# Last LayerNorm of an encoder layer: the bias of six tiles put into the output rows ahead, the scaled rows added by transfers

### What does this kernel compute?

```python
x = layer_norm(ALPHA * x + g1 * mix, ln1_g, ln1_b)
h = x * (1 + sc2) + sh2
y = hierarchical_moe(h, ...)                         # two experts per token
return layer_norm(ALPHA * x + g2 * y, ln2_g, ln2_b)  # (v - mean) * rstd * ln2_g + ln2_b
```

### Which lines change?

Tiles 4 to 9 get another last step. After the loop over experts SyncE writes the bias row into their 768 output rows, as six HBM-to-HBM transfers of 512 KB. When such a tile has its gain and its `f_rstd`, ScalarE multiplies it by `f_rstd` in place, two tiles behind its own statistics, and GpSimd issues a transfer that adds the tile to the output rows. TensorE's matmuls for tiles 8 and 9, the diagonals, the copies and the row of ones are gone, and so are VectorE's last steps for tiles 4 to 7.

```diff
-PE_TILES = (NT - 4, NT - 3)
+ADD_TILES = (4, 5, 6, 7, 8, 9)
...
 last_expert = sp.value_load(block_n[0:1, 2:3], min_val=NE - 1, max_val=MAXBLK - 1)
+for t in ADD_TILES:
+    q = 0 if t < SEQ_TILES[0][1] else 1
+    sp.dma_start(y_out[q][bass.ds((t - SEQ_TILES[q][0]) * P, P), :], bcast(ins["ln2_b"], D)).then_inc(S["bias_put"], 16)
 sp.wait_ge(S["x1_stored"], 16 * NT)
 sp.wait_ge(S["gu_used"], 4 * last_expert)
...
+def add_store(t):                                       # GpSimd
+    q = 0 if t < SEQ_TILES[0][1] else 1
+    pool.wait_ge(S["bias_put"], 16 * len(ADD_TILES))
+    pool.wait_ge(S["f_scaled"], ADD_TILES.index(t) + 1)
+    nc.gpsimd.dma_start(y_out[q][...], fin[t][:], accum_op=ALU.add).then_inc(S["f_added"], 16)
 for t in range(NT):
     ...
     nc.gpsimd.tensor_tensor(f_rstd[:, t:t + 1], f_varr[:, t:t + 1], half_neg[:], ALU.pow).then_inc(S["f_rstd_made"], 1)
+    if t - 2 in ADD_TILES:
+        add_store(t - 2)
...
-def f_copy(t):                                          # ScalarE
-    ...
 for t in range(NT):
     ...
-    if t >= 3 and t - 3 not in PE_TILES:
-        act.wait_ge(S["f_ready"], t - 2)
+    if t - 2 in ADD_TILES:
+        act.wait_ge(S["f_gained"], t - 1)
+        act.wait_ge(S["f_rstd_made"], t - 1)
+        nc.scalar.activation(fin[t - 2][:], fin[t - 2][:], ACT.Copy, scale=f_rstd[:, t - 2:t - 1]).then_inc(S["f_scaled"], 1)
+    if t >= 3 and t - 3 not in ADD_TILES:
+        act.wait_ge(S["f_ready"], ready_by(t - 3))
         f_store(t - 3)
-    if t - 1 in PE_TILES:
-        ...
-    if t - 2 in PE_TILES:
-        f_copy(t - 2)
...
-    if t >= 2 and t - 2 not in PE_TILES:                # VectorE
+    if t >= 2 and t - 2 not in ADD_TILES:
         f_scale(t - 2)
...
-for i, t in enumerate(PE_TILES):                        # TensorE
-    ...
-        mm(out, ones_row[:], ln2_b[0:1, n], start=True, stop=False)
-        mm(out, diag_r[:, i, :], fin[t][:, n], start=False, stop=True).then_inc(S["f_summed"], 1)
```

More of the change, by code:

```diff
@@ L335, in encoder @@
         diag = r.take("diag", [P, 2, NT, P])
-        diag_r = r.take("diag_r", [P, len(PE_TILES), P])
-        ones_row = r.take("ones_row", [1, P])
         assert r.at <= C0 + DN_SLOTS // 2 * 2 * D * 4
@@ L427, in encoder @@
             " y_idx y_scattered"
-            " last_loaded y_half y_summed f_gated f_taken f_stats f_rstd_made f_gained f_ready f_diag f_summed f_copied f_stored"
+            " last_loaded y_half y_summed f_gated f_taken f_stats f_rstd_made f_gained f_ready f_scaled bias_put f_added f_stored"
             " dve_steps pool_steps dve_carrier pool_carrier sp_carrier"
@@ L828, in _ @@
             pool.sem_inc(S["pool_carrier"], 1)
+            def add_store(t):
+                q = 0 if t < SEQ_TILES[0][1] else 1
+                pool.wait_ge(S["bias_put"], 16 * len(ADD_TILES))
+                pool.wait_ge(S["f_scaled"], ADD_TILES.index(t) + 1)
+                nc.gpsimd.dma_start(y_out[q][bass.ds((t - SEQ_TILES[q][0]) * P, P), :], fin[t][:], accum_op=ALU.add).then_inc(S["f_added"], 16)
             for t in range(NT):
@@ L1120, in f_store, with ready_by @@
                 nc.scalar.dma_start(y_out[q][bass.ds((t - SEQ_TILES[q][0]) * P, P), lo:hi], fin[t][:, lo:hi]).then_inc(S["f_stored"], 16)
-            def f_copy(t):
[L1123 to L1128, removed]
+            def ready_by(t):
+                return sum(u not in ADD_TILES for u in range(t + 1))
             for t in range(NT):
@@ L1134, in _ @@
                 nc.scalar.activation(squares[:], fin[t][:], ACT.Square, bias=f_mean[:, t:t + 1], accum_out=f_sqsum[:, t:t + 1]).then_inc(S["f_stats"], 1)
-                if t >= 3 and t - 3 not in PE_TILES:
-                    act.wait_ge(S["f_ready"], t - 2)
-                    f_store(t - 3)
-                if t - 1 in PE_TILES:
-                    act.wait_ge(S["f_rstd_made"], t)
-                    nc.scalar.activation(diag_r[:, PE_TILES.index(t - 1), :], ident[:], ACT.Copy, scale=f_rstd[:, t - 1:t]).then_inc(S["f_diag"], 1)
-                if t - 2 in PE_TILES:
-                    f_copy(t - 2)
-            act.wait_ge(S["f_ready"], NT - 1 - len(PE_TILES))
+                if t - 2 in ADD_TILES:
[4 more added lines that the diff above has]
+                    act.wait_ge(S["f_ready"], ready_by(t - 3))
+                    f_store(t - 3)
+            act.wait_ge(S["f_ready"], ready_by(NT - 2))
             f_store(NT - 2)
             for b in range(2):
-                act.wait_ge(S["f_ready"], NT - len(PE_TILES) + b)
+                act.wait_ge(S["f_ready"], ready_by(NT - 2) + 1 + b)
                 f_store(NT - 1, 512 * b, 512 * (b + 1))
-            act.wait_ge(S["f_stored"], 16 * (NT + 1))
+            act.wait_ge(S["f_stored"], 16 * (NT + 1 - len(ADD_TILES)))
+            act.wait_ge(S["f_added"], 16 * len(ADD_TILES))
         @block.vector
@@ L1634, in _ @@
             nv.tensor_scalar(row_sel[:], iota_t[:, 0:P], last_f[:, 0:1], None, ALU.is_equal).then_inc(S["list_dve"], 1)
-            st.done(nv.tensor_scalar(ones_row[:], iota_t[0:1, 0:P], 0.0, None, ALU.is_ge))
             st.done(nv.tensor_scalar(col_sel[:], iota_t[:, 0:2 * NT], last_f[:, 1:2], None, ALU.is_equal))
@@ L2151, in _ @@
                     mm(ps[bank + b][:], onehot[:, t, :], last_l[:, n], start=False, stop=True).then_inc(S["y_summed"], 1)
-            for i, t in enumerate(PE_TILES):
[L2153 to L2156, removed]
-                    mm(out, ones_row[:], ln2_b[0:1, n], start=True, stop=False)
-                    mm(out, diag_r[:, i, :], fin[t][:, n], start=False, stop=True).then_inc(S["f_summed"], 1)
 INPUTS = ["x_prompt", "x_sample", "c_prompt", "c_sample", "w_ada", "b_ada", "w_in", "v_norm_g", "v_norm_b",
```

### What did one profiled run look like?

One profiled execution on the slowest core, in us unless ns is written; L12 is line 12 of the kernel. 1 busy time (PEld: TensorE's weight loads), 2 busy tenths in 40 slices (PEclk: granted clock), 3 DMA queues, 4 the chain that ended last, 5 costly groups with the idle time before them and its releaser, 6 DMA issues.

```text
span 1245.0 us, 25374 instructions
## 1 busy us (share of the span) xinstructions
PE 1218.4 (98%) x7509; PEld 1002.6 (81%) x7510; DVE 904.6 (73%) x1138; ACT 614.2 (49%) x681; POOL 221.7 (18%) x282
## 2 busy tenths in 40 slices
PE   7999999999999999999999999999999999999897
PEld 7889999998888856888888888888888888888653
DVE  3555445577999888947886566645889988998497
ACT  3331101141223235646875475635777877787533
POOL 0042320000111102311212112111122221222122
PEclk9999999999999999999999999999999999999998
DMA  9953410046333578758997676956999999997994
GB/s 307 313 168 108 133 52 18 17 150 192 116 126 137 216 310 318 285 222 337 380 406 295 263 289 253 341 196 235 379 402 404 394 399 396 394 399 300 336 414 179
DMA packets 122712, 329.23 MB, mean 264 GB/s; under 512 B 12888, under 2 KB 44704, under 8 KB 122660
## 3 DMA queue, kind: packets, MB, share of 16 engines
q1 hardware_dynamic: 107700, 288.08, 62.0%
q0 software_dynamic: 13088, 34.13, 7.7%
q10 hardware_dynamic: 1872, 6.29, 1.3%
HBM read 296.97 MB, written 39.39 MB: 270 GB/s over the span
## 4 chain that ended last, share of the span: by engine, by line
PE 75%; DVE 11%; DMA 4%; issue 3%; SPq 2%; POOL 2%; ACT 2%; DVEq 0%; POOLq 0%; ACTq 0%
PE bank L1693 18%; PE bank L1695 18%; PE bank L1694 18%; PE bank L1706 4%; PE bank L1708 3%; PE bank L1707 3%; PE bank L2032 3%; DMA y<-y_rows 2%; POOL rstd L763 2%; PE bank L2070 1%; DVE h L1395 1%; PE bank L2146 1%; PE bank L2147 1%; DMA sh2b<-mod_rows 1%; PE bank L1753 1%
## 5 line engine op out<-in xcount | busy, mean ns | idle before, releaser
L1531 DVE TENSOR_TENSOR gu_l<-gu_raw,gu_h (+1 forms) x128 | 287.5, 2286 | 42.1 <-ACT gu_h L1013 31.1
L1013 ACT ACTIVATE gu_h<-gu_raw (+1 forms) x128 | 238.9, 1926 | 9.3 <-issue 7.9
L1693 PE MATMUL bank<-gu_h,xT_h 128*128 x608 | 240.3, 395 | 0.0
L1695 PE MATMUL bank<-gu_h,xT_l 128*128 x608 | 237.1, 390 | 0.0
L1694 PE MATMUL bank<-gu_l,xT_h 128*128 x608 | 236.5, 389 | 0.0
L1535 DVE TENSOR_TENSOR dn_l<-dn_raw,dn_h (+1 forms) x64 | 143.6, 2285 | 6.2 <-ACT dn_h L1017 5.4
L1695 PEld LDWEIGHTS bank<-gu_h,xT_l 128*128 128x128 f32 x608 | 114.1, 188 | 24.3
L1694 PEld LDWEIGHTS bank<-gu_l,xT_h 128*128 128x128 f32 x608 | 114.3, 188 | 22.5
L1693 PEld LDWEIGHTS bank<-gu_h,xT_h 128*128 128x128 f32 x608 | 114.2, 188 | 22.2
L1693 PE MATMUL bank<-dn_h,aT_h 128*128 (+1 forms) x308 | 123.2, 400 | 0.5 <-DVE aT_l L1545 0.5
L1695 PE MATMUL bank<-dn_h,aT_l 128*128 (+1 forms) x308 | 120.1, 390 | 0.0
(11 more groups left out here) (322 smaller groups left out, 2066.0 us busy)
## 6 DMA issues: line engine op xcount, KB each, us to landing
gu_raw<-in_w_gate_up SPq DMA_DIRECT2D x128, 1024.0 KB, 8.2
dn_raw<-in_w_down SPq DMA_DIRECT2D x64, 1024.0 KB
y<-y_rows SPq DMA_DIRECT2D x22, 512.0 KB, 9.3
ada_raw<-in_w_ada SPq DMA_DIRECT2D x20, 512.0 KB, 8.2
ada_raw<-in_w_ada SPq DMA_DIRECT2D x10, 1024.0 KB, 6.2
win_raw<-in_w_in SPq DMA_DIRECT2D x8, 768.0 KB, 9.0
h_rows<-h SPq DMA_DIRECT2D x12, 512.0 KB, 2.7
fin<-x_rows SPq DMA_DIRECT2D x12, 512.0 KB, 11.6
```

Source lines behind the costliest of these rows:

```text
L1013: nc.scalar.activation(gu_slot(gu_h, e, c), gu_slot(gu_raw, e, c), ACT.Copy).then_inc(S["gu_split_h"], 1)
L1531: nv.tensor_tensor(gu_slot(gu_l, e, c), gu_slot(gu_raw, e, c), gu_slot(gu_h, e, c).bitcast(F32), ALU.subtract).then_inc(S["gu_split_l"], 1)
L1693: mm(out, lh, rh, start=start, stop=False)
L1695: return mm(out, ll, rh, start=False, stop=stop)
```

### What were the times without the change?

| what | value |
|---|---|
| time, median of 3 runs | 1247.65 us (1246.14 to 1247.98) |
| the profiled execution: its own time, its span | 1246.76 us, 1245.0 us |
| busy over the span | PE 98%, DVE 73%, ACT 49%, POOL 18% |
| transfers over the span | 329.23 MB, mean 264 GB/s |
| queue of SyncE's transfers (q1) | 288.08 MB |
| queue of GpSimd's transfers (q0) | 34.13 MB |

### What happened to the run time?

Change in run time: +0.73%.

The changed kernel takes 1257.49 us (median of 4, 1257.06 to 1258.75) against 1247.24 us (median of 4), a ratio of 1.0073 with a 95% interval of 1.0060 to 1.0085: 0.7% slower. The profiled execution took 1257.39 us with a span of 1255.7 us, 10.7 us more than the span before.

A forecast was written before the change was run, and what follows sets the result against it. VectorE was taken to set the last stage's pace; relieving it gains 3 to 3.7 us, nearly all spent by sums about 2.5 us later through the bias transfers, giving 1246.5 us, range 1243.2 to 1250.8.

The forecast's parts named there:

- a gain of 3 to 3.7 us by relieving VectorE: Last stage: VectorE loses four tiles' last steps, 4.8 us in all, then waits for TensorE; worth 3 to 3.7 us.
- a loss by the six bias transfers: Before the last stage: 3.1 MB issued ahead of the residual loads delays the expert-row loads by 2 to 4 us.
- sums about 2.5 us later: TensorE's last-stage sums start and end about 2.5 us later, spending nearly all of the gain.
- the price of the transfers: Six bias transfers, 3.1 MB at the 415 GB/s of a full stretch, take 7.6 us.
- the 3 us that were free: In the 10 us before the first sums the DMA engines were free for only about 3 us.
- The other side: HBM-to-HBM puts before the last stage run at half rate: loads slip about 7 us, time about 1251 us.
- The end: Kernel end: the last added tile, issued by GpSimd after the last reciprocal root, lands about when the last plain store does.

### Why was the prediction wrong?

The forecast was 1246.5 us, a change within 0.2%, from a gain of 3 to 3.7 us by relieving VectorE and a loss by the six bias transfers: a delay of 2 to 4 us that they leave to the loads of expert rows, and sums about 2.5 us later. It came out at 1257.49 us, outside the range (1243.2 to 1250.8).

**The main cause.** SyncE issued the six transfers that write the bias into the output rows directly ahead of the loads of the last stage, where the DMA engines had about 3 us free, and they needed far more. TensorE's first sum of that stage moved from 1175.34 to 1185.80 us, and as the sums then run almost back to back to the end, the delay stayed. Moved to a stretch some 930 us earlier where the DMA engines were nearly idle, with everything else of the change in place, the same transfers cost nothing that shows, and the kernel took 1245.97 us, a ratio of 0.9974 to the kernel before (0.9960 to 0.9987). Put alone into the kernel before, they raised it from 1248.85 to 1259.90 us. So they explain the whole loss.

**The step that failed: the price of the transfers.** The prediction divided their 3.1 MB by 415 GB/s, the rate of a window in which rows went from HBM to SBUF, took 7.6 us, and set off the 3 us that were free. By these numbers 4.6 us are left, not the 2 to 4 us that it wrote or the 2.5 us that it used. And the transfers ran at about 200 GB/s with the DMA engines full (193 and 207 GB/s in two windows; 206 GB/s in the quiet stretch), at which 3.1 MB take about 15.5 us. They went from HBM to HBM in 768 pieces of 4 KB, all read from the same 4 KB. With 768 different rows as the source, which went out in pieces of 32 KB, the rate was 382 GB/s, and the first sum started at 1181.44 us. So of the 10.5 us, 4.4 came with the low rate, and 6.1 from traffic of that size at that place. Whether the one source row or the small pieces made the rate low stays open, since that run changed both.

**The path of the delay.** Even the 6.1 us are more than the 4.6 us left after the free time: the transfers did not only delay the loads behind them in SyncE's queue. The loads of expert rows are issued only when GpSimd's last scatter of expert rows has landed, and in the changed kernel this took 7.36 instead of 3.94 us, so that they were issued 3.1 us later. Then they stood behind what was left in SyncE's queue, and the first sum started 11.7 instead of 4.3 us after the first of them was issued, another 7.4 us. With the 768 different rows the scatter took 8.11 us and the loads were issued 4.1 us later (1175.09 against 1171.00); the other 2.0 us came after their issue. The scatter is not in the prediction's sum. The Trainium skill says in "DMA: Bandwidth & Descriptors", section "Issuing engines are not separate DMA queues", that transfers started by any engine run on the same 16 DMA engines and interleave; the trace agrees, since GpSimd's scatter took 3.4 us longer while SyncE's transfers filled the engines.

**The other side was named, and priced too low.** The prediction said that at half the rate the loads would slip by 7 us and the time be 1251 us, which already lay just above its own range. The rate was halved, but half of 415 GB/s makes 15.2 us, and less the 3 us that were free that is 12 us, not 7. With the forecast gain taken off, 12 us more than the 1247.65 us of before would have been about 1256 us. Measured were a delay of 10.5 us and a time of 1257.49 us.

**A cost that was not in the sum: the clock.** TensorE waited 12.97 us for its first rows, longer than the 2.20 us of before, and its granted clock fell to 0.50, that is to 1.2 GHz; the first pair of matmuls took 2.04 instead of 1.10 us, and the first half tile 4.14 instead of 2.26 us (1185.80 to 1189.94, 1175.34 to 1177.60). Of these 1.9 us, 0.8 was left at the end of the sums, where the delay was 11.25 us (1240.17 against 1228.92); the sums after the first half tile took 1.1 us less than before. The Trainium skill, "TensorE: Matmul & The Clock Gate", Part 1, says that the gate halves the clock of an idle TensorE; the trace agrees, with a granted clock of 0.50 from 1180 to 1185 us, in which TensorE did nothing.

**The gain came as described, a little smaller.** It was forecast that VectorE, freed of the last step of four tiles, would then wait for TensorE's sums, and that 3 to 3.7 us would come of it. VectorE did wait (0.61 us before the last half tile). The delay of 11.25 us at the end of the sums was 8.61 us at VectorE's end, so 2.64 us were given back. With the transfers moved early VectorE ended 3.01 us sooner than before, 0.37 us of which came with sums that ended earlier (1228.55), which leaves the same 2.64. Up to GpSimd's step for the last tile, in the chain behind the sums, it was 3.2 us (1243.76 against 1235.74 us, at a delay of 11.25); that step then took 0.96 instead of 0.39 us.

**The end was nearly right.** The last added tile was to land with the last plain store. From VectorE's last instruction to the end of the span it takes 7.9 us instead of 5.8. Issued as plain stores from the same place, with the bias transfers early, GpSimd's transfers landed after 3.1 us instead of 5.6 and this tail was 6.8 us instead of 7.9, but the timed runs with and without additions can't be told apart (1245.97 and 1245.15 us).

The sum of the spans: 10.46 for the later start, 0.79 up to the end of the sums, less 2.64 by VectorE's relief, and 2.09 at the end make 10.70 us, which is what the spans differ by (1255.7 against 1245.0).

### What carries over to other kernels?

A transfer that nothing waits for until much later is still not free: it takes its place in a queue and its share of the DMA engines, and what counts is what stands behind it in that queue and what other queues move beside it. Before adding one, look at the DMA share of the windows from its issue to the first load that an engine waits for, and issue it in a stretch that is really idle; here the same six transfers cost 11 us in one place and nothing that shows in another. Price a transfer by a row of the same kind, with the same ends, source and size of pieces: the rate of another kind was wrong by a factor of two here.

### What did the runs show of the hardware that was not expected?

- Writing 3.1 MB from HBM to HBM ran at 193 to 207 GB/s with the DMA engines full when it went in 768 pieces of 4 KB, all read from one 4 KB row, and at 382 GB/s when 768 different rows were read, which went in 96 pieces of 32 KB. Which of the two differences matters was not measured.
- Transfers that fill the DMA engines hold up a transfer of another queue: GpSimd's last scatter of expert rows landed after 7.36 and 8.11 us beside them, and after 3.94 us in the kernel before.
- Transfers that add to HBM keep the DMA engines busier than plain stores of the same bytes. The queue's lines of the two kernels with early bias transfers show it (packets, MB, share of 16 engines over the window from 1213 us to the end). With additions:

```profile
q0 software_dynamic: 864, 3.15, 58.2%
```

With plain stores:

```profile
q0 software_dynamic: 864, 3.15, 26.0%
```

For the same 3.15 MB that is 58.2% of 33 us against 26.0% of 30 us, 19.2 against 7.8 us of all 16 engines, about 2.5 times as much.
